# Mixer attention: scores ahead of the former pair's normalisation, biases of the next pair behind it, weight rooms handed back one piece later

## The chip, the cores and the metric

The kernel runs on one core of a Trainium2 chip. The metric is device time in microseconds, the median over runs of the whole program. A core has a matrix engine (PE, with its weight loads listed as PEld), a vector engine (DVE), an activation engine (ACT), a general engine (POOL) and a DMA queue fed by SP. Each engine works through its own instruction stream in order and waits on semaphores that other engines raise.

## The reference, cut to what matters

Two transformer blocks for one sequence of 256 tokens of width 1024, preceded by 16 meta tokens, all in float32. The part that the change touches is the token mixer of the first block: a projection `w_in`, a forgetting attention (FOX) and a sliding-window attention (SWA) of eight heads each, and gates.

```python
proj = h @ w_in                       # va, ka, qa, forget, kb, vb, qb, two gates of 1024
# FOX, one block of 128 queries, eight heads
s = einsum(q, k) * scale + c_q - c_k  # c: running sum of log forget gates
s = where(causal, s, NEG);  pr = softmax(s);  o_fox = pr @ v
# SWA: bias by distance, a sink per head in the denominator
s = einsum(q, k) * scale + bias;  mx = max(s, sink)
pr = exp(s - mx);  pr = pr / (sum(pr) + exp(sink - mx));  o_swa = pr @ v
y = sigmoid(ga) * (o_fox @ w_branch_fox) + sigmoid(gb) * (o_swa @ w_branch_swa)
return y @ w_out
```

## The kernel before

The whole program is written as one list of items by `two_blocks`; then one function per engine (`tensor_program`, `scalar_program`, `vector_program`, ...) walks this list and issues what the item asks of that engine. So the order of the items is the order of every engine's stream.

**Products.** Weights come in pieces of 256 rows by 512 columns (512 KB; half as wide for the keys and values of SWA). SP loads a piece into one of four raw slots. ACT makes `weights_hi` of it (L1931, the rounded part) and DVE makes `weights_lo` (L2101, what the rounding left), in one of six rooms. PE then multiplies three times for each of the two row blocks of a piece: hi by hi, lo by hi, hi by lo (L1815 to L1817). With 128 tokens to a tile, one piece and one tile are six matmuls, so one piece of the SWA query projection or of the gates is twelve, and a sixth of that is called a step below. `release` (L373) hands back the room of a piece when its last product is written down; `advance` then adds the split of the piece six places on.

**One-later mode.** A flag `one_later[0]` exists already and is used in the second block's attention (L1705). While it is set, `release` keeps the newest room for itself and hands back the one before; and a split's DVE half is not written directly behind its ACT half but at the end of the next `tick`, through `in_two` and `finish_splits` (L322). In the mixer the flag is off before the change.

**Attention.** `attend` (L1263) is a generator that `tick` (L289) advances one `yield` after each product, and two on every fifth. It works on 16 pairs of heads: pairs 0 to 3 are FOX for the first 128 queries (144 keys), 4 to 7 FOX for the second 128 (272 keys), 8 to 11 and 12 to 15 the same of SWA. Round i, two yields long, writes down: weighing the values with pair i-3 (L1905), transposing pair i-2 (L1826, copied out by ACT at L1943), normalising pair i-1 (DVE, L2317 and L2320, with a copy on POOL), and scoring pair i. Scoring is: two biases on DVE for FOX (L2290), two score products on PE (L1887 for FOX, L1892 for SWA), two reductions on DVE that add the bias and take the maximum (L2297, L2305), two exponentials on ACT (L2005). `prob` has three buffers, `fox_bias` two, the PSUM banks eight.

**Around it.** `mixer_in` (L1036) treats the projections. Keys and queries are normalised by head: squares on ACT (L1986), sums on DVE (L2218 to L2222), a power on POOL (L2521), two multiplications on DVE (L2226, L2229), a transposition on PE. The query projection of SWA is finished by that in the middle of the FOX pairs. Gates are kept by DVE (L2214). Stage `mix_in` is va, ka, qa (first call of `products`), then kvb, qb; `gates` is four blocks of four pieces.

Of the kernel before, what the change touches and what calls it, by code (L numbers as in the profile page):

```python
# [96 lines left out]
class Order:  # L97
# [5 lines left out]
    def add(self, kind, **fields):  # L103
        item = Item(kind=kind, n=self.count[kind], **fields)
        self.count[kind] += 1
        self.items.append(item)
        return item
# [113 lines left out]
def two_blocks(nc, w, out):  # L221
    stages, stream = plan(w)
    hold = ExitStack()

    def sb(name, shape, dt=F32, where=hold):
        return where.enter_context(nc.sbuf_tensor(name, shape, dt))
# [9 lines left out]
    x_t = Operand(sb("x_t_hi", [P, KC, KEYS], F32R), sb("x_t_lo", [P, KC, KEYS], F32R))  # L236
# [30 lines left out]
    def stat(n=1):  # L267
        used[0] += n
        assert used[0] <= 1024
        return stats[:, used[0] - n:used[0]]  # L270
# [40 lines left out]
    loads, splits, released, last_use, one_later = [], [], [], [], [False]  # L311
# [619 lines left out]
    def rsb(name, shape, dt=F32):  # L931
        return sb(name, shape, dt, region)
# [4 lines left out]
    gates = rsb("gates", [P, 2, 2 * D])  # L937
# [2 lines left out]
    qb_t, kb_t = rsb("qb_t", [P, HEADS // 2, SEQ]), rsb("kb_t", [P, SWA_KV, KEYS])  # L940
    swa_bias = rsb("swa_bias", [P, HEADS, MASK_W])
    fox_bias = Ring([rsb(f"fox_bias{i}", [P, KEYS]) for i in range(2)])
    prob = Ring([rsb(f"prob{i}", [P, 2, KEYS]) for i in range(3)])
    prob_t = Ring([rsb(f"prob_t{i}", [P, 4, P]) for i in range(2)])
    prob_meta = Ring([rsb(f"prob_meta{i}", [P, HEADS, N_META]) for i in range(2)])
# [190 lines left out]
    PAIRS = [(kind, t, p) for kind in ("fox", "swa") for t in TILES for p in range(HEADS // 2)]  # L1136

    def forget_bias(t, hd):

        bias, freed = fox_bias.take()  # L1140
        sums = h_t[:, hd, SEEN_FROM[t]:KEYS]
        w = KEYS - SEEN_FROM[t]
        add("fox_bias", to=bias[:, 0:w], minus_sums=sums, own=log_f_sum[:, t, hd:hd + 1],
            unseen=unseen[:, N_META * t:N_META * t + w], ready=tuple(sum_ready), freed=freed)
        return bias

    def score(kind, t, hd, bias, place, neg, total):

        keys = KEYS - SEEN_FROM[t]
        p, i = hd // 2, hd % 2  # L1150
        half = slice(HD * i, HD * (i + 1))
        pr, pr_freed = place
        common = {"prob": pr[:, i, 0:keys], "freed": pr_freed, "neg": neg[:, i:i + 1], "total": total[:, i:i + 1]}
        bank, freed = banks.take()
        if kind == "fox":
            item = add("fox_score", to=bank[:, 0:keys], q=qa_t[half, p, P * t:P * t + P], k=ka_t[half, p, SEEN_FROM[t]:KEYS],
                       bias=bias[:, 0:keys], ready=tuple(fox_ready), bank_freed=freed, **common)
            fox_bias.give(bias, item.on("dve"))
        else:
            g = hd // (HEADS // SWA_KV)  # L1160
            end = MASK_W if t == 0 else KEYS
            item = add("swa_score", to=bank[:, 0:keys], q=qb_t[half, p, P * t:P * t + P], k=kb_t[half, g, SEEN_FROM[t]:KEYS],
                       bias=swa_bias[:, hd, end - keys:end][:, ::-1], minus_sink=minus_sinks[:, hd:hd + 1],
                       ready=tuple(swa_ready), bank_freed=freed, **common)
        banks.give(bank, item.on("dve"))
        return item

    def score_pair(kind, t, p):
        pr, freed = prob.take()
        biases = [forget_bias(t, 2 * p + i) if kind == "fox" else None for i in range(2)]  # L1170
        neg, total = stat(2), stat(2)
        items = [score(kind, t, 2 * p + i, biases[i], (pr, freed), neg, total) for i in range(2)]
        extra = None
        if kind == "swa":
            extra = add("sink_sum", neg=neg, sinks=sinks[:, 2 * p:2 * p + 2], part=stat(2), to=stat(2),
                        scored=items[1].on("dve"))
        return pr, total, items[1].on("act"), extra

    def normalise_pair(kind, t, p, scored, unit):

        pr, total, mark, extra = scored
        keys = KEYS - SEEN_FROM[t]
        meta0 = FIRST_KEY[META] - SEEN_FROM[t]
        meta, meta_freed = unit["meta"]
        item = add("normalise", total=total, inv=stat(2), extra=None if extra is None else extra.to,
                   ready=(mark,) if extra is None else (mark, extra.on("act")),
                   probs=[pr[:, i, 0:keys] for i in range(2)], meta=meta[:, 2 * p:2 * p + 2, :],
                   meta_prob=pr[:, :, meta0:meta0 + N_META], meta_freed=meta_freed)
        unit["scored"] = item
        return pr, item  # L1190
# [72 lines left out]
    def attend():  # L1263

        units, scored, normed, turned, metas = {}, {}, {}, {}, {}
        n = len(PAIRS)
        for i in range(n + 4):
            if i < n:
                while len(fox_ready if PAIRS[i][0] == "fox" else swa_ready) < len(ALL_TILES) + len(TILES) or not sum_ready:
                    yield  # L1270
            if i >= 4 and PAIRS[i - 4][2] == HEADS // 2 - 1:
                kind, t, p = PAIRS[i - 4]
                weigh_meta(kind, t, *metas.pop((kind, t)), units[kind, t])
            if 3 <= i < n + 3:
                kind, t, p = PAIRS[i - 3]
                weigh_pair(kind, t, p, *turned.pop(i - 3), units[kind, t])
                if p == HEADS // 2 - 1:
                    metas[kind, t] = turn_meta(units[kind, t])
            if 2 <= i < n + 2:
                turned[i - 2] = turn_pair(*normed.pop(i - 2), PAIRS[i - 2][1])  # L1280
            if 1 <= i < n + 1:
                kind, t, p = PAIRS[i - 1]
                normed[i - 1] = normalise_pair(kind, t, p, scored.pop(i - 1), units[kind, t])
            if i < n:
                kind, t, p = PAIRS[i]
                if p == 0:
                    units[kind, t] = {"meta": prob_meta.take()}
                scored[i] = score_pair(kind, t, p)
            if i < n + 3:
                for _ in range(2):  # L1290
                    yield

    products(stages["mix_in"][:3], lambda b: (x_t, 0), mixer_in, lead=0, tail=0)
    chores.append(attend())
    products(stages["mix_in"][3:] + stages["gates"], lambda b: (x_t, 0), mixer_in, lead=0, tail=4)

    y_ready = {}

# [404 lines left out]
    normed = {}  # L1703
# [898 lines left out]
```

## Time and profile before

| what | us |
|---|---|
| median of three runs (1273.3 to 1276.93) | 1274.17 |
| the profiled execution's own time | 1272.83 |
| its span in the trace | 1271.1 |
| PE busy | 1229.4 |
| DVE busy | 786.4 |
| ACT busy | 653.7 |
| POOL busy | 92.8 |

The trace starts 0 at the beginning of the span. The mixer attention's scores stand between 288 and 361 us. Busy time of PE counts an instruction from its start to its modelled end, and pipelined matmuls overlap, so the distance from start to start is what a matmul costs in a row of them. The granted clock of PE is given by the profile as a share of full speed (1.00 is 2.4 GHz, 0.50 is 1.2 GHz).

### The profile page before, as it was taken

The numbers are of one execution on the slowest core, as the hardware profiler recorded it, in microseconds if no ns is written. First come the engines' busy times: TensorE is split into PE (matmuls) and PEld (weight loads), VectorE is DVE, ScalarE is ACT, GpSimd is POOL, SyncE is SP. The second block draws the span as 40 slices with busy tenths as digits, with TensorE's granted clock in tenths as the row PEclk, the third lists the DMA queues.
The fourth block names the chain that finished last, engine by engine and source line by source line (L and its number), as shares of the span: only waits on it lengthen the run. The fifth ranks groups of instructions, "written<-read, shape, count | busy, mean of one in ns | idle before, by whom it ended". The sixth has DMA issues, their size and how long they took to land.

```text
span 1271.1 us, 18705 instructions
## 1 busy us (share of the span) xinstructions
PE 1229.4 (97%) x7425; PEld 1060.0 (83%) x7425; DVE 786.4 (62%) x1242; ACT 653.7 (51%) x1025; POOL 92.8 (7%) x134
## 2 busy tenths in 40 slices
PE   7999999998999999999999999999999989999997
PEld 7999999675777899998788899888776678998885
DVE  5575655367757666555566766545877667664456
ACT  6454443644546555444465655443557546554434
POOL 3000000122000000000100000000104220000000
PEclk9999999999999999999999999999989999999999
DMA  8665465453335556646555755654655337556642
GB/s 227 197 219 182 155 184 175 112 166 113 98 100 167 165 174 224 197 151 219 165 190 181 232 181 173 208 185 150 211 167 165 119 97 232 194 172 200 188 148 93
DMA packets 112615, 218.52 MB, mean 172 GB/s; under 512 B 7314, under 2 KB 12450, under 8 KB 112400
## 3 DMA queue, kind: packets, MB, share of 16 engines
q1 hardware_dynamic: 111248, 214.62, 53.5%
q0 software_dynamic: 1280, 2.71, 1.2%
q8 instruction: 59, 0.97, 0.3%
q14 instruction: 28, 0.23, 0.1%
HBM read 216.22 MB, written 1.08 MB: 171 GB/s over the span
## 4 chain that ended last, share of the span: by engine, by line
PE 81%; DVE 9%; ACT 4%; issue 4%; POOL 1%; DMA 1%; DVEq 0%; POOLq 0%; SPq 0%; ACTq 0%
PE bank L1815 26%; PE bank L1817 26%; PE bank L1816 25%; DVE weights_lo L2101 2%; PE bank L1826 2%; ACT weights_hi L1931 2%; ACT prob L2005 1%; DVE h L2170 1%; PE bank L1898 1%; DVE prob L2320 0%; DVE row L2130 0%; DMA h<-in_x 0%; DMA weights_raw<-in_a_w_in 0%; DVE x_t_lo L2109 0%; ACT squares L1950 0%
## 5 line engine op out<-in xcount | busy, mean ns | idle before, releaser
L2101 DVE TENSOR_TENSOR weights_lo<-weights_raw,weights_hi 128x1024 fp32r<-128x1024 f32 (+1 forms) x381 | 450.0, 1196 | 301.3 <-ACT weights_hi L1931 300.3
L1931 ACT ACTIVATE weights_hi<-weights_raw 128x1024 fp32r<-128x1024 f32 (+1 forms) x396 | 403.3, 1033 | 307.8 <-PE bank L1817 271.7
L1815 PE MATMUL bank<-x_t_hi,weights_hi 128*128 128x256 f32 (+1 forms) x1088 | 310.2, 285 | 1.8 <-DVE weights_lo L2101 1.8
L1817 PE MATMUL bank<-x_t_hi,weights_lo 128*128 128x256 f32 (+1 forms) x1088 | 308.0, 283 | 0.0
L1816 PE MATMUL bank<-x_t_lo,weights_hi 128*128 128x256 f32 (+1 forms) x1088 | 307.5, 283 | 0.0
L1815 PE MATMUL bank<-weights_hi,x_t_hi 128*128 128x512 f32 (+2 forms) x568 | 231.2, 407 | 10.4 <-DVE weights_lo L2101 5.9
L1816 PE MATMUL bank<-weights_lo,x_t_hi 128*128 128x512 f32 (+2 forms) x568 | 222.5, 392 | 0.0
L1817 PE MATMUL bank<-weights_hi,x_t_lo 128*128 128x512 f32 (+2 forms) x568 | 221.5, 390 | 0.0
L1815 PEld LDWEIGHTS bank<-x_t_hi,weights_hi 128*128 128x128 f32 x1088 | 205.7, 189 | 2.7 <-DVE weights_lo L2101 2.2
L1816 PEld LDWEIGHTS bank<-x_t_lo,weights_hi 128*128 128x128 f32 x1088 | 206.1, 189 | 0.1
L1817 PEld LDWEIGHTS bank<-x_t_hi,weights_lo 128*128 128x128 f32 x1088 | 205.5, 189 | 0.0
L1815 PEld LDWEIGHTS bank<-weights_hi,x_t_hi 128*128 128x128 f32 (+1 forms) x568 | 105.3, 185 | 46.7 <-issue 9.5
L1817 PEld LDWEIGHTS bank<-weights_hi,x_t_lo 128*128 128x128 f32 (+1 forms) x568 | 105.2, 185 | 26.1
L1816 PEld LDWEIGHTS bank<-weights_lo,x_t_hi 128*128 128x128 f32 (+1 forms) x568 | 105.4, 185 | 20.6
L1815 PE MATMUL bank<-weights_hi,mlp_hid_hi 128*128 128x512 f32 x256 | 101.8, 398 | 0.0
L1816 PE MATMUL bank<-weights_lo,mlp_hid_hi 128*128 128x512 f32 x256 | 101.5, 396 | 0.0
L1817 PE MATMUL bank<-weights_hi,mlp_hid_lo 128*128 128x512 f32 x256 | 101.4, 396 | 0.0
L2517 POOL TENSOR_TENSOR stats<-stats,minus_half 128x1 f32<-128x1 f32 (+1 forms) x32 | 19.4, 607 | 588.9 <-DVE stats L2121 588.9
L1817 PEld LDWEIGHTS bank<-weights_hi,mlp_hid_lo 128*128 128x128 f32 x256 | 48.2, 188 | 11.7
L1816 PEld LDWEIGHTS bank<-weights_lo,mlp_hid_hi 128*128 128x128 f32 x256 | 48.2, 188 | 11.5
L1815 PEld LDWEIGHTS bank<-weights_hi,mlp_hid_hi 128*128 128x128 f32 x256 | 48.2, 188 | 11.5
L1817 PE MATMUL bank<-ffn_hid_hi,weights_lo 128*128 128x272 f32 x176 | 50.9, 289 | 0.0
(310 smaller groups left out, 1364.3 us busy)
## 6 DMA issues: line engine op xcount, KB each, us to landing
weights_raw<-in_ffn_w_in SPq DMA_DIRECT2D x80, 512.0 KB, 4.6
weights_raw<-in_f_w_up SPq DMA_DIRECT2D x64, 512.0 KB, 4.3
weights_raw<-in_f_w_down SPq DMA_DIRECT2D x64, 512.0 KB, 4.7
weights_raw<-in_ffn_w_out SPq DMA_DIRECT2D x44, 512.0 KB, 4.6
weights_raw<-in_w_in SPq DMA_DIRECT2D x32, 512.0 KB, 3.7
weights_raw<-in_b_w_qkv SPq DMA_DIRECT2D x24, 512.0 KB, 4.3
weights_raw<-in_a_w_in SPq DMA_DIRECT2D x16, 512.0 KB, 5.2
weights_raw<-in_ple_w_gate SPq DMA_DIRECT2D x16, 512.0 KB, 4.6
```

What stands on the lines that cost most here:

```text
L1815: pe.matmul(it.to, sh, mh, start=it.first and i == 0, stop=False)
L1816: pe.matmul(it.to, sh, ml, start=False, stop=False)
L1817: last = pe.matmul(it.to, sl, mh, start=False, stop=it.last and end)
L1826: last = pe.transpose(to, rows, ident[0:n, 0:n])
L1898: last = pe.matmul(to, q, k, start=True, stop=True)
L1931: act.activation(it.hi, it.source, ACT.Copy).then_inc(signal["split.act"], 1)
L2005: act.activation(it.prob, it.prob, ACT.Exp, bias=it.neg, scale=-1.0, accum_out=it.total).then_inc(signal[f"{it.kind}.act"], 1)
L2101: dve.tensor_tensor(it.lo, it.source, it.hi.bitcast(F32), ALU.subtract).then_inc(signal["split.dve"], 1)
L2170: dve.scalar_tensor_tensor(out=it.to, in0=it.part, scalar=it.scale, in1=it.to, op0=ALU.mult, op1=ALU.add).then_inc(signal["add_normed.dve" ...
L2517: pool.tensor_tensor(it.to, it.m, it.half, ALU.pow).then_inc(signal["rsqrt.pool"], 1)
```

## The change

`score_pair` no longer writes the biases; `biases_of_pair` does, and keeps them in `bias_of`. In a round, the score of pair i is written down ahead of the normalisation of pair i-1, and the biases of pair i+1 behind it. `one_later` is set for the kvb and qb projections and the first two blocks of gates, and cleared for the last two.

```diff
+    def biases_of_pair(i):
+        kind, t, p = PAIRS[i]
+        if kind == "fox":
+            bias_of[t, p] = [forget_bias(t, 2 * p + j) for j in range(2)]
+
     def score_pair(kind, t, p):
         pr, freed = prob.take()
-        biases = [forget_bias(t, 2 * p + i) if kind == "fox" else None for i in range(2)]
+        biases = bias_of.pop((t, p)) if kind == "fox" else [None, None]
...
-            if 1 <= i < n + 1:
-                kind, t, p = PAIRS[i - 1]
-                normed[i - 1] = normalise_pair(kind, t, p, scored.pop(i - 1), units[kind, t])
+            if i == 0:
+                biases_of_pair(0)
             if i < n:
                 kind, t, p = PAIRS[i]
...
                 scored[i] = score_pair(kind, t, p)
+            if 1 <= i < n + 1:
+                kind, t, p = PAIRS[i - 1]
+                normed[i - 1] = normalise_pair(kind, t, p, scored.pop(i - 1), units[kind, t])
+            if i + 1 < n:
+                biases_of_pair(i + 1)
...
-    products(stages["mix_in"][3:] + stages["gates"], lambda b: (x_t, 0), mixer_in, lead=0, tail=4)
+    one_later[0] = True
+    products(stages["mix_in"][3:] + stages["gates"][:2], lambda b: (x_t, 0), mixer_in, lead=0, tail=0)
+    one_later[0] = False
+    products(stages["gates"][2:], lambda b: (x_t, 0), mixer_in, lead=0, tail=4)
```

Lines of the changed kernel are 14 higher here: its L2119 is a `weights_lo` written at the end of a tick, L2311 the FOX reduction, L2331 and L2334 the normalisation, L2304 the biases, L2240 and L2243 the two multiplications by head. PE's stream, its waits included, and SP's stream are the same rows in the same order in both kernels. ACT has the same instructions; it has one `weights_hi` fewer ahead of the evictions of kvb and one more behind pair 14's exponentials, and each of those between belongs to the piece before.

**Place 1: DVE, pairs 0 and 1.** `prob0`, `bank0` and so on are the buffers. Before, from the biases of pair 0 to the first reduction of pair 1:

```order
L2290 SCALAR_TENSOR_TENSOR fox_bias1<-h_t,log_f_sum,causal_neg_between_zeros 128x144
L2297 ISA prob0,stats<-bank0,fox_bias0 128x144
...
L2297 ISA prob0,stats<-bank2,fox_bias1 128x144
...
L2101 TENSOR_TENSOR weights_lo<-weights_raw,weights_hi 128x1024
L2317 RECIPROCAL stats<-stats 128x2
L2320 TENSOR_SCALAR prob0<-prob0,stats 128x144 x2
L2290 SCALAR_TENSOR_TENSOR fox_bias0<-h_t,log_f_sum,causal_neg_between_zeros 128x144
...
L2297 ISA prob1,stats<-bank7,fox_bias0 128x144
```

The same place in the changed kernel, up to the normalisation of pair 0:

```order
L2304 SCALAR_TENSOR_TENSOR fox_bias1<-h_t,log_f_sum,causal_neg_between_zeros 128x144
L2311 ISA prob0,stats<-bank0,fox_bias0 128x144
...
L2311 ISA prob0,stats<-bank2,fox_bias1 128x144
...
L2304 SCALAR_TENSOR_TENSOR fox_bias0<-h_t,log_f_sum,causal_neg_between_zeros 128x144
...
L2119 TENSOR_TENSOR weights_lo<-weights_raw,weights_hi 128x1024
L2311 ISA prob1,stats<-bank7,fox_bias0 128x144
...
L2311 ISA prob1,stats<-bank6,fox_bias1 128x144
...
L2331 RECIPROCAL stats<-stats 128x2
L2334 TENSOR_SCALAR prob0<-prob0,stats 128x144 x2
```

The biases of pair 1 moved from behind the `weights_lo` to ahead of it, and the normalisation of pair 0 from ahead of pair 1's reductions to behind them; the `weights_lo` still stands between the two pairs' reductions.

**Place 2: DVE, some ten microseconds ahead of pair 0.** `head_rows0` and `head_rows1` are the FOX queries of the two tiles; `temp2` belongs to the SWA keys. Before:

```order
L2222 TENSOR_SCALAR stats<-stats 128x8
L2101 TENSOR_TENSOR weights_lo<-weights_raw,weights_hi 128x1024
L2226 TENSOR_TENSOR head_rows0<-bank5,stats 128x512
L2229 TENSOR_TENSOR head_rows0<-head_rows0,head_gains 128x512
L2101 TENSOR_TENSOR weights_lo<-weights_raw,weights_hi 128x1024
L2226 TENSOR_TENSOR head_rows1<-bank0,stats 128x512
L2229 TENSOR_TENSOR head_rows1<-head_rows1,head_gains 128x512
L2101 TENSOR_TENSOR weights_lo<-weights_raw,weights_hi 128x1024
```

Changed:

```order
L2236 TENSOR_SCALAR stats<-stats 128x8
L2240 TENSOR_TENSOR head_rows0<-bank5,stats 128x512
L2243 TENSOR_TENSOR head_rows0<-head_rows0,head_gains 128x512
L2240 TENSOR_TENSOR head_rows1<-bank0,stats 128x512
L2243 TENSOR_TENSOR head_rows1<-head_rows1,head_gains 128x512
L2119 TENSOR_TENSOR weights_lo<-weights_raw,weights_hi 128x1024
L2232 TENSOR_SCALAR stats<-stats 128x1
L2234 TENSOR_REDUCE stats<-temp2 128x2
```

The two `weights_lo` ahead of the queries moved behind them; from here to pair 0's biases there are three `weights_lo` where there were four.

## Rows read from the trace of the kernel before

**Rows 1.** The page's first part: busy us, share of the span, instructions.

```profile
PE 1229.4 (97%) x7425; PEld 1060.0 (83%) x7425; DVE 786.4 (62%) x1242; ACT 653.7 (51%) x1025; POOL 92.8 (7%) x134
```

**Rows 2.** Waits of PE, 286 to 372 us: total us, times, longest.

```profile
PE bank L1826 <- DVE prob L2320: 3.6, 5, 1.5
PE bank L1887 <- DVE stats L2297: 1.3, 3, 0.8
PE bank L1905 <- ACT prob_t L1943: 0.5, 1, 0.5
```

**Rows 3.** Windows of 1 us: PE, PEld, DVE, ACT, POOL busy; clock; DMA; GB/s.

```profile
296.00:297.00 1.00, 0.44 (x2) 0.20 (x2) 1.00 (x5) 0.00 (x0) 0.28 (x1) 1.00 0.36 37
...
310.00:311.00 1.00, 0.00 (x0) 0.00 (x0) 0.93 (x4) 0.00 (x0) 1.00 (x1) 1.00 0.23 23
...
312.00:313.00 1.00, 0.39 (x2) 0.39 (x3) 0.92 (x5) 0.41 (x1) 1.00 (x2) 0.51 0.80 307
...
318.00:319.00 1.00, 1.00 (x5) 0.71 (x4) 1.00 (x3) 0.00 (x0) 0.42 (x1) 0.58 0.93 363
```

**Rows 4.** Chain that ended last, between two pairs' reductions: start, us, what.

```profile
292.30 0.27 DVE prob L2297
...
292.61 0.25 ACT prob L2005
...
293.52 0.96 ACT weights_hi L1931
...
294.50 1.23 DVE weights_lo L2101
295.73 0.09 DVE stats L2317
...
296.34 0.35 DVE fox_bias L2290 x2
...
296.81 0.30 DVE prob L2297
```

**Rows 5.** Timeline of DVE, sums by head and a pair of 272 keys: start, us, instruction.

```profile
307.66 0.69 DVE L2220 TENSOR_REDUCE stats<-head_rows 128x8 f32<-128x512 f32 x1 [1.16 <-ACT head_rows L1986]
...
317.16 0.16 DVE L2317 RECIPROCAL stats<-stats 128x2 f32<-128x2 f32 x1
...
317.90 0.91 DVE L2290 SCALAR_TENSOR_TENSOR fox_bias<-h_t,log_f_sum,causal_neg_between_zeros 128x272 f32<-128x272 f32 x2
318.72 0.43 DVE L2297 CUSTOM_DVE_ANT_0 prob<-bank,fox_bias 128x272 f32<-128x272 f32 x1
```

**Rows 6.** Timelines of POOL and DVE ahead of pair 0.

```profile
276.61 1.64 POOL L2521 TENSOR_TENSOR stats<-stats,minus_half 128x8 f32<-128x8 f32 x1 [8.27 <-DVE stats L2222]
280.29 2.60 POOL L2521 TENSOR_TENSOR stats<-stats,minus_half 128x8 f32<-128x8 f32 x1 [2.04 <-DVE stats L2222]
...
280.17 1.23 DVE L2101 TENSOR_TENSOR weights_lo<-weights_raw,weights_hi 128x1024 fp32r<-128x1024 f32 x1
281.31 0.68 DVE L2226 TENSOR_TENSOR head_rows<-bank,stats 128x512 f32<-128x512 f32 x1
```

**Rows 7.** Timeline of PE at its waits; in brackets idle time before, and releaser.

```profile
296.39 0.44 PE L1826 MATMUL bank<-identity,prob 128*128 128x128 f32 x2 [0.50 <-DVE prob L2320]
300.93 0.44 PE L1826 MATMUL bank<-identity,prob 128*128 128x128 f32 x2 [0.54 <-DVE prob L2320]
311.41 0.44 PE L1826 MATMUL bank<-identity,prob 128*128 128x128 f32 x2 [1.49 <-DVE prob L2320]
312.61 1.63 PE L1887 MATMUL bank<-ka_t,qa_t 64*128 64x272 f32 x4 [0.76 <-DVE stats L2297]
318.04 1.02 PE L1826 MATMUL bank<-identity,prob 128*128 128x128 f32 x4
331.24 0.52 PE L1892 MATMUL bank<-kb_t,qb_t 64*128 64x144 f32 x4 [0.17 <-ACT qb_t L1943]
369.44 0.66 PE L1826 MATMUL bank<-identity,prob 128*128 128x128 f32 x4 [0.78 <-DVE prob L2320]
```

More of the change, by code:

```diff
@@ L942, in two_blocks @@
     fox_bias = Ring([rsb(f"fox_bias{i}", [P, KEYS]) for i in range(2)])
+    bias_of = {}
     prob = Ring([rsb(f"prob{i}", [P, 2, KEYS]) for i in range(3)])
```

## The prediction

> **What bounds the kernel now.** First the busy shares: PE is busy for 97% of the span [rows 1], so the time is PE's stream plus the places where PE waits or runs at a lower clock. Then PE's waits in the stretch of the mixer attention [rows 2]. The reader is to see that they have DVE and ACT behind them and not a transfer: the normalised `prob` 3.6 us in five waits, the reductions of the scores 1.3 in three, the copied-out `prob_t` 0.5 in one; with 0.17 for the SWA queries [rows 7] that is 5.6 us. Then the windows: PE's granted clock is still 1.00 at 310 us while PE stands still, and 0.51 two microseconds later, until it returns to full speed within 318 to 319 [rows 3]. The start rows show what came before: waits of 1.49 and 0.76 within 2.7 us [rows 7]. At 295 to 301 us there are waits too, PE is busy for 0.44 of a microsecond there, and the clock stays at 1.00 [rows 3]. From 312.61 to about 318.8 PE does 6.2 us of work at 1.2 GHz instead of 2.4, which costs 3.1. So 5.6 + 3.1 = 8.7 us is the most that this stretch can give.
>
> Last the chain that ended last. Between 292 and 331 us it doesn't run through PE but round a loop of DVE and ACT. One turn of it [rows 4], in steps from start to start: reduction 0.31, the two exponentials 0.91, `weights_hi` 0.98, `weights_lo` 1.23, normalisation 0.61, biases 0.47; then the next pair's reduction, 4.51 us after the former. PE needs less for its round: from pair 1's transposition at 300.93 to pair 3's at 311.41 are two rounds, 10.48 less waits of 1.49 and 0.3 (the remainder of the five) is 8.7, or 4.3 each [rows 2, 7]. The loop is longer than PE's round, so DVE falls behind PE, and PE meets it at every transposition. With 272 keys the normalisation takes 0.74 and the biases 0.82 [rows 5], and twice the sums by head and the multiplications of the SWA queries come into the loop.
>
> **The change part by part.**
>
> *Normalisation behind the next score, biases ahead of it.* No instruction is added or removed; PE's stream and SP's loads keep their order. In the loop the normalisation (0.61, later 0.74) and the biases (0.47, later 0.82) now lie where DVE waits for ACT's `weights_hi`, or behind the reduction. The `weights_lo` still stands between two pairs' reductions, so the loop goes on as reduction 0.31, exponentials 0.91, `weights_hi` 0.98, `weights_lo` 1.23: 3.43 us [rows 4]. That is under PE's 4.3. DVE's own work for a pair of 144 keys, 1.23 + 0.5 + 0.61 + 0.47 = 2.8, is under it too. So DVE should catch up, and PE should stop waiting after some pairs. What is late instead: each normalisation comes behind a reduction of the next pair, and the transposition queued on PE behind it (with weighing, score and products behind that) needs it. Three places are worked out.
>
> *Pair 0's transposition.* The chain of pair 0 starts nearly as before. DVE has one `weights_lo` fewer ahead of it, 1.14 less [rows 6]; but the multiplications of the second query tile now come straight behind the first's, and these wait for POOL's power. DVE would be through the first tile at 280.17 + 2 x 0.68 = 281.5, and POOL ends at 280.29 + 2.60 = 282.9 [rows 6]: 1.4 more. So pair 0's reduction starts some 0.25 later, at 292.55. Then 0.31 + 0.91 + 0.98 + 1.23 bring pair 1's reduction to 295.98, both halves 0.5, the normalisation of pair 0 0.61: 297.1. PE is there at 296.39 - 0.50 = 295.9 [rows 7]: a wait of 1.2, where it was 0.50. POOL's same instruction took 1.64 when DVE stood idle [rows 6]; with that the wait is 0.2. I take the longer, since DVE isn't idle there at first.
>
> The Trainium skill, "SBUF — State Buffer", section "Who interferes with whom", says that a DVE instruction with two SBUF inputs contends with a GpSimd instruction that reads SBUF, one blocking the other. The trace agrees: 2.60 beside a `weights_lo` (two SBUF inputs), 1.64 without one, and the `weights_lo` covers 1.0 of it. By that rule only the second multiplication of the first tile (0.68) would stand in POOL's way after the change, and the wait would be 0.9; I estimate 0.3 us of gain from it and leave it out of the sum.
>
> *Pair 1's transposition.* Pair 2 reduces one loop later, at 299.4; with 0.5 and 0.61 the normalisation of pair 1 ends at 300.5. PE's own work between the two transpositions was 4.54 less 0.35, 0.46 and 0.54 of waits, 3.2 [rows 2, 7]: it arrives at 300.3, or up to 0.4 earlier for the modelled ends. Wait 0.2 to 0.6, I take 0.5.
>
> *Pair 4's transposition.* Here DVE has most to do. From the normalisation of pair 1 to that of pair 4: biases 0.47 + 0.82 + 0.82, reductions 0.5 + 0.8 + 0.8, normalisations 0.61 + 0.61 + 0.74, two `weights_lo` 2.3, sums by head twice (0.69 and two short ones, 1.0 each), one pair of multiplications 1.4 [rows 4 to 6]: 11.9 us, to 312.4. PE's own way from 300.93 to 318.04 was 17.1, less waits of 0.3, 1.49 and 0.76 and less 2.7 for the half clock since 312.61: 11.9 [rows 2, 7]. The two come out even; I take a wait of 0.3. Behind it PE has weighing by the meta tokens and twice six product matmuls, and DVE one pair with no sums by head, so no wait follows; the SWA queries' 0.17 and pair 15's 0.78 [rows 7] go as well, since DVE is ahead by then.
>
> *Rooms a piece later.* Six rooms leave four pieces of cover instead of five. A round holds one piece at most (two yields, of which every fifth product takes two), so four pieces are four rounds of 4.3 or more, 17 us, against a DVE that is about one round behind PE at the worst (DVE reduces pair 1 at 296.81, PE transposes pair 0, a round after it scored pair 1, at 296.39) [rows 4, 7]. SP's loads wait for the split four pieces before, which stays ahead by the same count. At pair 14 two splits come together, and DVE runs them before pair 15's reduction; 2.3 us more in one loop, of which PE sees nothing as long as pair 14's normalisation ends ahead of its transposition, with two rounds of 4.3 between. I cost this part at nothing; its own merit is that DVE's half no longer follows ACT's half at once, which the loop above already counts.
>
> **The sum.** Given back 5.6 + 3.1, new waits 1.2 + 0.5 + 0.3: 6.7 us. A wait is listed from the modelled end of the matmul before, somewhat later than where the next could have started; for ten waits that go I add 0.5, by choice between nothing and 0.1 each. That makes 7.2. The profiled execution took 1272.83 (its span 1271.1 and 1.7 around it) and would take 1265.6; it lies 1.3 below the median of the runs. From the median, 1274.17 - 7.2 = 1267.0.
>
> **The rivals.** A difference under 0.3%, 3.8 us, can't be told from none here: faster means below 1270.3, slower above 1278.0.
>
> *The clock falls all the same.* Against: waits of 1.2 and 0.5 at 296 to 301 are about those of before, which left it at 1.00 [rows 3]. For: 1.2 comes in one piece now, and at pair 4 the account is even, so that 1 us more on DVE there is a wait of over 1 us, like the 1.49 ahead of the fall. Price 3.1, with the longer wait 3.1 + 1: 1271.1.
>
> *The change doesn't do what it says.* DVE goes on waiting for ACT because the `weights_lo` stays between the reductions, and what the loop gains goes into normalisations that come later by a reduction (0.5, then 0.8) at eight FOX pairs: 8 x 0.65 = 5.2 of the 7.2. Against: 3.43 is under 4.3. Time 1272.2.
>
> *Slower: products run out of weights.* The place is the gate pieces beside the FOX pairs, with four pieces of cover. It decides once the split is more than 17 us behind PE. Then every piece waits for `weights_hi` and `weights_lo`, 2.2 us, and the clock falls; over four pieces 8.8 + 3.1 in place of the gain: 1274.2 + 11.9 = 1286. Against: the lag of one round, and no wait for `weights_lo` in the stretch [rows 2].
>
> **How the numbers follow.** Forecast 0.77; clock 0.11, of which 0.01 still falls below 1270.3; loop unchanged 0.08; slower 0.04. Faster 0.78, same 0.18, slower 0.04. The low end takes POOL's 1.64 (1.0 more gain), the full 0.1 for each listed wait (0.5) and the lower level of the profiled execution (1.3): 1264.2, about 1264; the high end takes in the clock's price, 1271.6. Outside are the slow case, most of the unchanged loop and a little below.
>
> **What would show it.** Right: PE's waits for the normalised `prob` fall from five to three at most, at pairs 0, 1 and 4; the clock stays at 1.00 between 310 and 320; reductions of neighbouring FOX pairs lie nearer 4.3 than 4.5 to 6.6 us; DVE's idle time ahead of `weights_lo` shrinks. Wrong: PE waits for `weights_lo`, a wait of more than 1.3 us for `prob`, or a stretch at 0.50.

## The result and the profile after

The changed kernel takes 1264.16 us (median of four runs, 1263.87 to 1265.08) against 1273.74 for the kernel before (four runs, 1272.57 to 1276.93): ratio 0.9921, 95% interval 0.9903 to 0.9940, or 9.6 us. A second comparison gave 1264.9 against 1273.54, 0.9932 (0.9908 to 0.9956). The direction is the one forecast; the size, 7.2 us (to 1267.0), was too small.

| | before | after |
|---|---|---|
| the profiled execution's own time, us | 1272.83 | 1264.04 |
| its span | 1271.1 | 1262.3 |
| from the first FOX score to pair 15's transposition, on PE | 81.12 | 72.78 |

The last row is the distance between the starts of two PE instructions (288.32 and 369.44 before); it is called the stretch below. It is the measure used there, because it holds the attention and little else, and it repeats: a second trace of each kernel gave 81.15 and 72.79. So the attention itself gained 8.3 us.

The page's first part after the change, to be held against [rows 1]:

```profile
PE 1225.9 (97%) x7425; PEld 1057.3 (84%) x7425; DVE 786.5 (62%) x1242; ACT 655.7 (52%) x1025; POOL 94.3 (7%) x134
```

The shares say almost nothing, as before: the same work, in a span 8.8 us shorter. PE's waits between 286 and 372 us (total us, times, longest), against [rows 2]:

```profile
PE bank L1840 <- DVE prob L2334: 1.4, 3, 0.5
PE bank L1901 <- ACT qa_t L1957: 0.3, 1, 0.3
```

Three waits for the normalised `prob` are left, and nothing behind DVE's reductions, behind `prob_t` or the SWA queries. PE's timeline shows where they are, and the two ends of the measure (in brackets the idle time before and its releaser), against [rows 7]:

```profile
288.72 0.52 PE L1901 MATMUL bank<-ka_t,qa_t 64*128 64x144 f32 x4 [0.32 <-ACT qa_t L1957]
...
296.77 0.44 PE L1840 MATMUL bank<-identity,prob 128*128 128x128 f32 x2 [0.48 <-DVE prob L2334]
...
300.14 0.44 PE L1840 MATMUL bank<-identity,prob 128*128 128x128 f32 x2 [0.53 <-DVE prob L2334]
...
312.36 0.66 PE L1840 MATMUL bank<-identity,prob 128*128 128x128 f32 x4 [0.36 <-DVE prob L2334]
...
361.50 0.66 PE L1840 MATMUL bank<-identity,prob 128*128 128x128 f32 x4
```

They are the transpositions of pairs 0, 1 and 4. The loop of DVE and ACT, on DVE's timeline, against [rows 4]:

```profile
292.21 0.29 DVE L2311 CUSTOM_DVE_ANT_0 prob<-bank,fox_bias 128x144 f32<-128x144 f32 x1
...
294.43 1.23 DVE L2119 TENSOR_TENSOR weights_lo<-weights_raw,weights_hi 128x1024 fp32r<-128x1024 f32 x1 [1.14 <-ACT weights_hi L1945]
295.57 0.30 DVE L2311 CUSTOM_DVE_ANT_0 prob<-bank,fox_bias 128x144 f32<-128x144 f32 x1
...
297.80 1.23 DVE L2119 TENSOR_TENSOR weights_lo<-weights_raw,weights_hi 128x1024 fp32r<-128x1024 f32 x1 [0.52 <-ACT weights_hi L1945]
298.94 0.30 DVE L2311 CUSTOM_DVE_ANT_0 prob<-bank,fox_bias 128x144 f32<-128x144 f32 x1
...
301.19 0.31 DVE L2311 CUSTOM_DVE_ANT_0 prob<-bank,fox_bias 128x144 f32<-128x144 f32 x1 [0.55 <-PE bank L1901]
```

The first reductions of pairs 0, 1 and 2 are 3.36 and 3.37 us apart, 4.5 before. Before, DVE stood idle for 1.70 us in front of `weights_lo` in both of these rounds, the first of them being

```profile
294.50 1.23 DVE L2101 TENSOR_TENSOR weights_lo<-weights_raw,weights_hi 128x1024 fp32r<-128x1024 f32 x1 [1.70 <-ACT weights_hi L1931]
```

Now the idle time is 1.14 where the next pair's biases lie in it, and 0.52 where the normalisation lies in it too. Between pairs 2 and 3 there is no `weights_lo`, and at pair 3 DVE waits for PE's score: here the loop no longer binds. Last the clock, in windows of 10 us (length, then busy us and instructions of PE, PEld, DVE, ACT and POOL, granted clock, DMA share, GB/s), before and then after the change:

```profile
310.00:320.00 10.00, 7.67 (x25) 4.66 (x25) 8.09 (x24) 3.13 (x9) 3.50 (x4) 0.66 0.37 105
```

```profile
310.00:320.00 10.00, 9.64 (x58) 6.77 (x58) 9.41 (x27) 5.03 (x13) 0.84 (x2) 1.00 0.38 107
```

The stretch at 1.2 GHz is gone.

### The profile page after: what moved, and what is told of

Its sections match the earlier page's. It is cut to its first block, busy times and chain, and to the rows that moved or that the text cites. A ratio compares the mean times of both kernels' runs of the same rounds, so it can differ in the third digit from the quotient of the medians.

```text
span 1262.3 us, 18701 instructions
## 1 busy us (share of the span) xinstructions
PE 1225.9 (97%) x7425; PEld 1057.3 (84%) x7425; DVE 786.5 (62%) x1242; ACT 655.7 (52%) x1025; POOL 94.3 (7%) x134
## 3 DMA queue, kind: packets, MB, share of 16 engines
HBM read 216.22 MB, written 1.08 MB: 172 GB/s over the span
## 4 chain that ended last, share of the span: by engine, by line
PE 85%; DVE 7%; issue 3%; ACT 2%; POOL 1%; DMA 1%; DVEq 0%; POOLq 0%; SPq 0%; ACTq 0%
PE bank L1829 27%; PE bank L1831 26%; PE bank L1830 26%; PE bank L1840 3%; DVE weights_lo L2115 2%; PE bank L1919 1%; ACT weights_hi L1945 1%; DVE h L2184 1%; DVE row L2144 1%; PE bank L1912 1%; ACT squares L1964 0%; DVE weights_lo L2119 0%; DVE x_t_lo L2123 0%; DMA h<-in_x 0%; DMA weights_raw<-in_ple_w_proj 0%
## 5 line engine op out<-in xcount | busy, mean ns | idle before, releaser
L2115 DVE TENSOR_TENSOR weights_lo<-weights_raw,weights_hi 128x1024 fp32r<-128x1024 f32 (+1 forms) x366 | 431.3, 1194 | 281.0 <-ACT weights_hi L1945 280.0
```

What stands on the lines that cost most here:

```text
L2115: dve.tensor_tensor(it.lo, it.source, it.hi.bitcast(F32), ALU.subtract).then_inc(signal["split.dve"], 1)
```

## The experiments

Three theories stood against each other. **A**: the loop is shortened because normalisation and biases leave it, and one-later only moves `weights_lo`; that is the prediction. **B**: the placing of `weights_lo` by one-later is what counts. **C**: the half-clock stretch is chance, and it alone made the difference.

**The parts, one by one.** Eight kernels have the three parts in every combination. The order alone (score first, early biases):

```diff
-    one_later[0] = True
-    products(stages["mix_in"][3:] + stages["gates"][:2], lambda b: (x_t, 0), mixer_in, lead=0, tail=0)
-    one_later[0] = False
-    products(stages["gates"][2:], lambda b: (x_t, 0), mixer_in, lead=0, tail=4)
+    products(stages["mix_in"][3:] + stages["gates"], lambda b: (x_t, 0), mixer_in, lead=0, tail=4)
```

> The change without its one-later part: scores ahead of the former pair's normalisation and biases of the next pair behind it, rooms handed back as before. Theory A (the loop of DVE and ACT is shortened because normalisation and biases leave it; one-later only moves weights_lo): the reductions of pairs 1 and 2 lie about 3.4 us apart as in the changed kernel (4.51 before), PE's waits for the normalised prob stay under 2 us in all, the clock stays at 1.00 in the attention, and the time is within 1.5 us of the changed kernel, 1264 to 1266. Rival B (the placing of weights_lo by one-later is what counts): the loop is still about 4.5 us, PE waits for prob 3 us and more and the time is near before, 1272 to 1274. Rival C (only the half-clock stretch at 312 us made the difference, and it is chance): 1270.5 with the stretch gone and the waits as before.

One-later alone (the kernel before, with these lines for its one call):

```diff
-    products(stages["mix_in"][3:] + stages["gates"], lambda b: (x_t, 0), mixer_in, lead=0, tail=4)
+    one_later[0] = True
+    products(stages["mix_in"][3:] + stages["gates"][:2], lambda b: (x_t, 0), mixer_in, lead=0, tail=0)
+    one_later[0] = False
+    products(stages["gates"][2:], lambda b: (x_t, 0), mixer_in, lead=0, tail=4)
```

> The kernel before with the one-later part alone: the order of scores, normalisation and biases is that of before. Theory A: the loop keeps normalisation and biases, 4.5 us; PE's waits for prob stay about 3.6 us; two weights_lo fewer stand ahead of the queries, so pair 0 may start up to 0.5 us earlier or later; time 1271 to 1274.5, and the half-clock stretch stays unless the wait ahead of it (1.49 us at pair 3) shrinks below 0.8. Rival B: 1264 to 1267, with PE's waits for prob under 2 us. Rival C: 1270.5 if the stretch goes, whatever the loop does.

The change without the early biases:

```diff
-        biases = bias_of.pop((t, p)) if kind == "fox" else [None, None]
+        biases = [forget_bias(t, 2 * p + i) if kind == "fox" else None for i in range(2)]
...
-            if i + 1 < n:
-                biases_of_pair(i + 1)
```

> The change, but the biases stay where they were, ahead of the pair's own reductions and behind the weights_lo: only the normalisation leaves the loop. Theory A: loop 0.31 + 0.91 + 0.98 + 1.23 + 0.47 = 3.9 us, under PE's round of 4.3, so DVE still catches up, one or two rounds later: PE waits for prob at pairs 0 and 1 by about 0.5 us more each (1.0 and 1.0), small waits behind; clock stays; time 1265 to 1267. If DVE's whole work and not the loop's length counts, the time is that of the changed kernel, 1264. Rival B: as the changed kernel too, 1264. Rival: with 272 keys, where the biases are 0.82, the wait at pair 4 grows over 1 us and the clock falls: 1268 to 1270.

The change without the early score (the normalisation back ahead of it):

```diff
+            if 1 <= i < n + 1:
+                kind, t, p = PAIRS[i - 1]
+                normed[i - 1] = normalise_pair(kind, t, p, scored.pop(i - 1), units[kind, t])
             if i == 0:
                 biases_of_pair(0)
...
-            if 1 <= i < n + 1:
-                kind, t, p = PAIRS[i - 1]
-                normed[i - 1] = normalise_pair(kind, t, p, scored.pop(i - 1), units[kind, t])
             if i + 1 < n:
                 biases_of_pair(i + 1)
```

> The change, but a pair's normalisation stays ahead of the next pair's reductions: only the biases leave the loop. Theory A: loop 0.31 + 0.91 + 0.98 + 1.23 + 0.61 = 4.0 us, under PE's round of 4.3; the normalisation itself no longer waits for a reduction of the next pair, so PE's waits at pairs 0 and 1 are no longer than 0.5 each; time 1264 to 1266, with the clock at 1.00. If the normalisation's leaving the loop is the necessary half: waits for prob of 3 us and more, 1269 to 1272. Rival B: 1264.

And each half of the order without one-later; their edits are the last two, each together with the first:

> Of the change only the score ahead of the former pair's normalisation; biases and rooms as before. Loop 3.9 us. If the parts simply add (3.9 of this with one_later gave 2.4 us more than one_later alone), the attention from first score to pair 15's transposition takes 78.7 us. If it is a matter of getting the loop under PE's round, which either half does, it takes 76.5 to 77.7 like both halves together without one_later (76.54): small waits at pairs 0 to 2, about 1.1 each, and then the wait at pair 4 (1.8 with both halves) grows to 2 or more with a half-clock stretch behind. Time 1268 to 1271.

> Of the change only the early biases; order of score and normalisation and rooms as before. Loop 4.0 us. If the parts add (this with one_later gave 3.1 us more than one_later alone): 78.0 us from first score to pair 15's transposition. If either half suffices: 76.0 to 77.2, with waits of 0.5 at pairs 0 to 2 and one of 1.5 or more near pair 4, where five weights_lo stand between the reductions of pairs 0 and 5 as before (four with one_later). A half-clock stretch follows if that wait is as long as 1.5. Time 1267 to 1271; without the stretch 1266.

Measured. "Loop" is the distance of the first reductions of pairs 0, 1 and 2; "waits" the sum of PE's listed waits from 286 to 372 us, without the one for `qa_t`, which all have; "clock" what the windows between 290 and 320 us lost to 1.2 GHz while PE was at work; "stretch" the distance from the first score to pair 15's transposition; these four come from one trace of each kernel. The ratio is to the kernel before as timed beside it (medians 1273.74 to 1275.02), with its interval.

| score first | early biases | one later | loop | waits | clock | stretch | median | ratio |
|---|---|---|---|---|---|---|---|---|
| | | | 4.53 | 5.6 | 3.1 | 81.12 | 1273.74 | |
| x | | | 3.92 | 5.0 | 1.7 | 78.06 | 1269.56 | 0.9961 (0.9944 to 0.9978) |
| | x | | 3.98 | 4.7 | 1.7 | 78.33 | 1267.86 | 0.9960 (0.9939 to 0.9982) |
| x | x | | 3.37 | 3.3 | 1.7 | 76.54 | 1268.99 | 0.9960 (0.9947 to 0.9973) |
| | | x | 4.54 | 3.9 | 0 | 76.55 | 1268.74 | 0.9959 (0.9945 to 0.9973) |
| x | | x | 3.93 | 2.8 | 0 | 74.18 | 1265.80 | 0.9938 (0.9921 to 0.9954) |
| | x | x | 3.98 | 2.0 | 0 | 73.44 | 1265.54 | 0.9939 (0.9924 to 0.9953) |
| x | x | x | 3.37 | 1.4 | 0 | 72.78 | 1264.16 | 0.9921 (0.9903 to 0.9940) |

The loop obeys theory A to 0.06 us: the early biases take 0.55 out of it, the early score 0.6, one-later nothing. But the time does not follow the loop alone. Neither A (1264 to 1266 for the order alone) nor B (1264 to 1267 for one-later alone) came out: each is worth about half, 4.6 us of the stretch against 8.3 for both. Early score and early biases alone gained 3.1 and 2.8, together no more than those 4.6. The times of the four kernels at 0.9959 to 0.9961 can't be told apart; the stretch is what tells the rest of the rows from each other. Two rows show why A and B fell short. The order alone has the loop of the changed kernel, and then one long wait at pair 4:

```profile
296.10 0.44 PE L1837 MATMUL bank<-identity,prob 128*128 128x128 f32 x2 [1.00 <-DVE prob L2331]
299.46 0.44 PE L1837 MATMUL bank<-identity,prob 128*128 128x128 f32 x2 [0.52 <-DVE prob L2331]
313.31 0.66 PE L1837 MATMUL bank<-identity,prob 128*128 128x128 f32 x4 [1.80 <-DVE prob L2331]
```

with the clock lowered behind it:

```profile
310.00:320.00 10.00, 8.18 (x39) 5.65 (x37) 8.67 (x24) 4.06 (x11) 0.84 (x2) 0.83 0.20 54
```

One-later alone keeps the long loop twice and then skips a `weights_lo`; DVE's timeline, reductions of pairs 1, 2 and 3:

```profile
295.79 0.30 DVE L2300 CUSTOM_DVE_ANT_0 prob<-bank,fox_bias 128x144 f32<-128x144 f32 x1
...
298.03 1.23 DVE L2108 TENSOR_TENSOR weights_lo<-weights_raw,weights_hi 128x1024 fp32r<-128x1024 f32 x1 [1.70 <-ACT weights_hi L1934]
300.34 0.30 DVE L2300 CUSTOM_DVE_ANT_0 prob<-bank,fox_bias 128x144 f32<-128x144 f32 x1
...
302.80 0.30 DVE L2300 CUSTOM_DVE_ANT_0 prob<-bank,fox_bias 128x144 f32<-128x144 f32 x1
...
303.25 1.22 DVE L2108 TENSOR_TENSOR weights_lo<-weights_raw,weights_hi 128x1024 fp32r<-128x1024 f32 x1
```

From pair 1 to pair 2 it is 4.55 us; from pair 2 to pair 3, with no `weights_lo` between them, 2.46. DVE runs five `weights_lo` between the first reductions of pairs 0 and 5 in all four kernels without one-later, four in all four with it. Of these five, three stand between the normalisations of pairs 1 and 4 with the order alone:

```profile
300.49 1.23 DVE L2112 TENSOR_TENSOR weights_lo<-weights_raw,weights_hi 128x1024 fp32r<-128x1024 f32 x1 [0.52 <-ACT weights_hi L1942]
...
304.52 1.23 DVE L2112 TENSOR_TENSOR weights_lo<-weights_raw,weights_hi 128x1024 fp32r<-128x1024 f32 x1
...
309.23 1.23 DVE L2112 TENSOR_TENSOR weights_lo<-weights_raw,weights_hi 128x1024 fp32r<-128x1024 f32 x1 [0.34 <-ACT weights_hi L1942]
```

In the changed kernel there are two:

```profile
303.09 1.22 DVE L2119 TENSOR_TENSOR weights_lo<-weights_raw,weights_hi 128x1024 fp32r<-128x1024 f32 x1
...
308.30 1.22 DVE L2119 TENSOR_TENSOR weights_lo<-weights_raw,weights_hi 128x1024 fp32r<-128x1024 f32 x1
```

PE's wait behind them, at pair 4, is 1.80 in the first and 0.36 in the second. So one-later takes 1.2 us of DVE work, and the wait for ACT's `weights_hi` with it, out of the part where DVE has most to do. One-later is two things, the room kept for one piece more and the DVE half written at the end of the next tick; no run separates them.

The table also nearly closes the account. Take waits and clock from the stretch: the changed kernel leaves 72.78 - 1.4 = 71.4, and so do four others, 71.4 to 71.5 (74.18 - 2.8, 73.44 - 2.0, 78.06 - 5.0 - 1.7, 76.54 - 3.3 - 1.7). I take that for PE's own work. The kernel before leaves 72.4, one-later alone 72.7 and the early biases alone 71.9; these have ten, seven and seven waits, the others three or four. That would fit if a listed wait were short by some 0.1 us (0.07 to 0.18 in these three), since the list starts from the modelled end of the matmul before; no run measures it by itself.

**Theory C: is the stretch at 1.2 GHz chance?** The kernel before, once more:

> The kernel before once more, against itself, for a second trace. With the loop of 4.5 us and the wait of 1.49 at pair 3, the waits of PE are those of the first trace to 0.1 us. If the half-clock stretch behind them comes each time, 81.1 us again from first score to pair 15's transposition; if the stretch is chance, 77.7 to 78, and then the change's sure gain in the attention is 5 us and not 8.3. Time 1272 to 1276.

It measured 1275.49 against 1274.63 (ratio 1.0, 0.9986 to 1.0015), the stretch from first score to pair 15's transposition 81.15, waits of 1.49 and 0.74 at pair 3's transposition and the score behind it, and the window again:

```profile
310.00:320.00 10.00, 7.70 (x27) 4.61 (x25) 8.09 (x26) 2.96 (x9) 4.03 (x4) 0.66 0.37 105
```

So in this place both traces of the kernel before show it, and both of the changed kernel have 1.00 throughout. The timed runs point the same way: the granted clock, as the mean over a run, was 0.988 to 0.995 in the kernel before (0.991 on average) and 0.993 to 0.997 in the ten runs of the changed one (0.995), which over the span is some 4 us less lost, though it doesn't say where. So C falls for these two kernels. Of the eight kernels in the table all four without one-later have a lowered clock between 290 and 320 us, and none of the four with it; for the six in between that rests on one trace each. What doesn't hold is a bound by the length of a wait. With the early score alone:

```profile
294.19 0.44 PE L1833 MATMUL bank<-identity,prob 128*128 128x128 f32 x2 [1.55 <-DVE prob L2327]
...
313.90 0.66 PE L1833 MATMUL bank<-identity,prob 128*128 128x128 f32 x4 [2.62 <-DVE prob L2327]
```

the first wait was followed by a lowered clock, the longer one was not:

```profile
290.00:300.00 10.00, 8.45 (x40) 5.60 (x39) 6.48 (x21) 6.12 (x18) 0.42 (x2) 0.83 0.37 105
...
310.00:320.00 10.00, 7.36 (x47) 5.23 (x46) 8.82 (x25) 4.55 (x12) 0.42 (x2) 1.00 0.20 54
```

**The start of pair 0.** Here the prediction had taken the longer of two durations of POOL. To get the old place of `weights_lo` back, one-later is set only from the SWA queries on:

```diff
+    products(stages["mix_in"][3:4], lambda b: (x_t, 0), mixer_in, lead=0, tail=0)
     one_later[0] = True
-    products(stages["mix_in"][3:] + stages["gates"][:2], lambda b: (x_t, 0), mixer_in, lead=0, tail=0)
+    products(stages["mix_in"][4:] + stages["gates"][:2], lambda b: (x_t, 0), mixer_in, lead=0, tail=0)
```

> The change with one_later set only from the query projection of SWA on, not for its keys and values: a weights_lo stands again ahead of the FOX query multiplications, and none between the reductions of pairs 0 and 1. Theory A (what counts is which weights_lo stands between which reductions): POOL's power for the second query tile takes 2.6 us again (1.64 in the changed kernel), pair 0's reduction comes 4.0 us after its first score (3.5 in the changed kernel, 4.0 before), but pair 1's follows within 1 us, so PE doesn't wait at pair 0 nor pair 1; 0.5 to 1.0 us better than the changed kernel in the attention, time 1262.5 to 1264. Rival: a later pair 0 is what hurts; then a wait of 1.0 us at pair 0, as with the order alone, and 0.5 us slower than the changed kernel.

Measured beside the changed kernel itself:

> The changed kernel itself, timed and profiled once more beside the next three. From its first score (288.72 us in its first trace) to pair 15's transposition it should again take 8.3 us less than the kernel before, with PE's waits for prob at pairs 0, 1 and 4 alone, about 0.5, 0.5 and 0.4. If half-clock stretches elsewhere (near 245, 915 and 1030 us) come and go in tens of microseconds of the program that no edit touches, they move the whole time by up to 3.4 us each, while this difference stays. Time 1262 to 1268.

1262.93 (ratio 0.9920, 0.9898 to 0.9942) against 1264.9, and 71.63 us against 72.79. The power of the second query tile on POOL, in the changed kernel and then here:

```profile
280.69 1.64 POOL L2535 TENSOR_TENSOR stats<-stats,minus_half 128x8 f32<-128x8 f32 x1 [2.04 <-DVE stats L2236]
```

```profile
280.45 2.60 POOL L2536 TENSOR_TENSOR stats<-stats,minus_half 128x8 f32<-128x8 f32 x1 [2.02 <-DVE stats L2237]
```

So it is 2.60 with a `weights_lo` running at its start (before, here, and 2.59 with the order alone) and 1.64 with a multiplication there instead (the changed kernel and the others with one-later from the keys on); of the fourteen traces seven have the one and seven the other. The later start cost nothing here, because the `weights_lo` that moved ahead no longer stands between pairs 0 and 1: their first reductions are 1.01 us apart, PE waits at neither of them, and its waits from 286 to 372 us are

```profile
PE bank L1841 <- DVE prob L2335: 0.3, 1, 0.3
PE bank L1902 <- ACT qa_t L1958: 0.3, 1, 0.3
```

The stretch is 1.15 us better than with the change, as theory A's account has it; the intervals of the two times overlap. A second way to the same waits, DVE's 2.8 us for the SWA keys behind pair 0 instead of ahead of it:

```diff
-        defer(by_head, 2)
+        defer(by_head, 2 if name == "fox" else 4)
...
-        defer(scale_rows, 4 if heads == HEADS else 2)
+        defer(scale_rows, 4)
```

> The change, and the multiplications and copies for the SWA keys and values (2.8 us on DVE ahead of pair 0) written down two steps later, behind pair 0's reductions. Theory A: pair 0's reduction comes some 2.5 us earlier against its score and DVE works the keys off where it waited for weights_hi; PE's waits at pairs 0 and 1 (0.5 each) go or shrink to 0.2, the one at pair 4 stays at 0.3; 0.7 to 1.2 us better than the changed kernel: 1263. Rival: the 2.8 us now stand between the reductions of pairs 0 and 1, the loop there is 5 us and PE waits 1 us and more at pair 1's transposition: 1265.

1263.35 (0.9918, 0.9897 to 0.9939). Pair 0's reduction came 0.66 us after its first score instead of 3.49, and PE's waits at pairs 0 and 1 fell to 0.21 and 0.31; the rival's long loop between these two (5.7 us) is there, and does little harm, because pair 0 is so early. The stretch is 72.40, only 0.4 better where the waits fell by 0.9 (the times' intervals overlap here too): two matmuls for the SWA meta values (busy for 0.48) stood ahead of the first score and now stand behind it, inside the stretch.

**A wait and the clock behind it, by themselves.** Fifty microseconds ahead of the attention PE stands for 2.0 us in both kernels until ACT has stored the meta tokens' FOX values, and the clock falls behind that. Their copies are written down two steps later:

```diff
-        defer(by_head, 2)
+        defer(by_head, 4 if name == "fox" else 2)
```

> The change, and the copies of the meta tokens' values for FOX written down two steps later, 50 us ahead of the attention, where PE stands still for 2.0 us at 236 us and its clock is at 0.50 for 3.4 to 6.8 us right behind. This measures by itself what a wait followed by a half-clock stretch costs. If the stretch comes of the wait: both go, 2.0 + 1.7 to 3.4 = 3.7 to 5.4 us, time 1259 to 1261. If the stretch has another cause (the small matmuls of the forget gates, say): 2.0 us alone, time 1262.

1261.24 (0.9907, 0.9885 to 0.9929). Windows of 10 us, the changed kernel and then this one:

```profile
230.00:240.00 10.00, 8.01 (x30) 4.43 (x29) 6.28 (x8) 9.05 (x13) 0.54 (x1) 0.91 0.60 191
240.00:250.00 10.00, 9.48 (x44) 5.75 (x43) 2.53 (x11) 2.55 (x8) 0.00 (x0) 0.75 0.07 21
```

```profile
230.00:240.00 10.00, 10.00 (x44) 6.13 (x43) 6.51 (x8) 8.94 (x14) 0.54 (x1) 1.00 0.62 194
240.00:250.00 10.00, 9.48 (x53) 6.70 (x51) 4.37 (x13) 4.34 (x9) 0.00 (x0) 1.00 0.15 44
```

Wait and lowered clock both go. The same product starts at 253.59 instead of 259.03: 5.4 us, 2.0 for the wait and 3.4 for the clock (0.9 and 2.5 by the two windows). The attention behind it is unchanged, 72.78. The median fell by less, 3.7 us (1264.9 to 1261.24), and the clock's part is not as sure as the wait's: the second trace of the changed kernel has the same wait and lost 1.7 behind it instead of 3.4, and three other kernels with this wait kept 1.00 (last section). So these runs price a fall of the clock; that this wait always brings one they don't show.

**Both better edits together**, for a version that beats the change:

> The two edits that were better than the changed kernel, together: one_later from the SWA queries on, and the copies of the meta tokens' values for FOX two steps later. They stand 50 us apart on PE, so they should add: from first score to pair 15's transposition 71.6 us (72.78 in the changed kernel, 81.12 before), no wait of 2.0 us at 236 us and no half-clock stretch right behind it. Time 1262.9 - 3.7 = 1259.2, at 1258 to 1261. If the copies' move only shifted where the clock falls, a stretch shows up in the attention and the gain is under 2 us.

1258.75 us, 0.9877 (0.9857 to 0.9897): 16 us under the kernel before and some 6 under the changed one. The stretch is 71.62, no wait at 236 us, the clock at 1.00 from 230 to 320 us. They add, as expected.

## Where the prediction failed, and what of it held

The forecast of 1267.0 us was 2.8 too high. In the mechanism the step that failed is "I cost this part at nothing", said of the rooms handed back a piece later: without that part the attention gained 4.6 us instead of 8.3, and the clock still fell. In the sum two terms had the wrong size: the new wait at pair 0, 1.2 against 0.48 measured, and the allowance for modelled ends, 0.5 where the account above leaves 1.0. These two are 1.1 of the 2.8; the rest, 1.2 outside the attention and 0.4 by which the fourth run lowered the median of the kernel before (1274.17 to 1273.74), no run ties to the change.

- **What bounds the kernel, and what can be had.** Right in the main. The loop of DVE and ACT got its new length, 3.37 where 3.43 was forecast, and the waits behind it shrank; it was a cause, but not the only one (see the rooms below). The clock's price of 3.1 us came back.
- **Pairs 1 and 4.** Right: waits of 0.53 and 0.36 where 0.5 and 0.3 were forecast. Pair 15 and the SWA queries no longer wait.
- **Pair 0's transposition.** Wrong: 1.2 was forecast, 0.48 measured. The step that failed is "I take the longer, since DVE isn't idle there at first": POOL's power took 1.64, not 2.60. The working put the two side by side and chose the wrong row; in these traces what counts is not that DVE is busy but what DVE runs when POOL starts, and the diff had taken exactly that `weights_lo` away. With 1.64 the working gives 0.2; pair 0's reduction came 3.49 us behind its first score where that working has 3.3, and no run explains the remainder. The Trainium skill, "SBUF — State Buffer", section "Who interferes with whom", names the kind of instruction that contends, and adds that issue order decides which of the two is blocked. The trace of the kernel before agrees: its `weights_lo` began 0.12 us ahead of POOL's instruction, which took 2.60. The price of 0.9 that the prediction worked out from the rule counted the second multiplication (two inputs in SBUF, begun 0.55 us after POOL's instruction) as an obstacle; in the trace it is none, POOL took 1.64 as when alone, and the multiplication, issued second, wasn't held up either (0.69, as elsewhere).
- **The allowance for modelled ends.** Too small by the account above: 0.5 was chosen between 0 and 1.0, and the kernel before leaves 72.4 - 71.4 = 1.0. This is a remainder and not a measurement.
- **The sum.** 8.7 to be had, less 1.4 of new waits (2.0 forecast), plus 1.0 (0.5 forecast): 8.3, the measured gain of the attention. The 0.6 from the waits is measured; since the other 0.5 is what the account left over, it is no check that the sum closes.
- **The rest of the 9.6.** 1.2 us lie outside the attention and are no effect that any run ties to the change. A lowered clock in other stages comes and goes: the two traces of the kernel before differ by 3.0 us in their span, and one of them has a stretch at 1.2 GHz near 1036 us that the other lacks.
- **"Rooms a piece later ... I cost this part at nothing."** The error of the mechanism, which the total hides. Without this part the gain in the attention is 4.6 us, not 8.3, and the clock still falls. The prediction knew the piece: its account for pair 4 counts "two weights_lo". It didn't ask how many there would be without one-later (three), and so gave the clock's 3.1 us to the order, which alone brings back 1.4 of it. It also means that the 1264.16 for the whole change says little about the worth of either part.
- **The rivals.** The clock stayed up with the change, but the rival's reason, DVE's account at pair 4 being even, is what the order alone ran into (1.80 there). "The loop is unchanged" is excluded by the reductions, "products run out of weights" by the waits: none for `weights_lo` between 286 and 372 us.

## What to carry to other kernels

When a change has several parts, work out the sum for each part alone, even the one that seems to be only a companion; here two halves of equal worth looked like one cause and a detail. Where an engine falls behind over several rounds, count its work from the first round to the one that has most to do, not only the length of a round: one `weights_lo` more in that part went with a wait of 1.80 us instead of 0.36, and with a lowered clock behind it. A duration that depends on what another engine runs has to be taken from the row whose neighbour stands there after the change.

## What the runs showed of the hardware that was not expected

A wait of about 2.0 us on PE at 236 us is in twelve traces; in nine of them the clock is lowered behind it, in three it stays at 1.00 throughout (early score alone, early biases alone, the SWA keys behind pair 0, whose edits all lie behind that place). In the attention, waits of 1.01 and 1.08 close together were followed by 1.2 GHz (early biases alone), one of 2.62 was not (early score alone), and three of 1.04, 1.09 and 0.62 were not either (no early biases). So from a wait's length alone these runs don't tell whether the clock falls.

Nor does one kernel always repeat in one place. In the attention the two traces of the kernel before do. Near 1036 us both have a wait of 2.82, and only the second has a lowered clock behind it:

```profile
1030.00:1040.00 10.00, 7.18 (x38) 5.77 (x37) 5.40 (x9) 2.41 (x4) 1.01 (x1) 1.00 0.32 104
```

```profile
1030.00:1040.00 10.00, 7.18 (x32) 5.77 (x31) 5.19 (x9) 2.60 (x4) 1.01 (x1) 0.80 0.33 105
```

So one trace shows that the clock fell there in that execution, not that it does so in each.
